# Zero-padded queries, stationary sample values and one-hot rows with the tokens innermost in a streaming encoder step

## What was changed

Both attentions load each half of q into a buffer of its own with the other half zero, so that the scores contract over all 128 partitions, with the whole of k. The padded sample queries become two buffers in the same way. In the sliding attention the sample tile's values take v as the stationary operand, with the 2 x 16 turned probabilities of a sequence moving; the result, transposed, is copied by ScalarE and turned back by two matmuls with the identity. In the retrieval `right` is stored as [second key, token], written in that order by VectorE and ScalarE, and read by TensorE with a step of 8 elements.

```diff
 # differential attention (the sliding one likewise)
-        q = [sb(f"q{s}", [P, N]) for s in range(2)]
+        q = [[sb(f"q{s}{m}", [P, N]) for m in range(2)] for s in range(2)]
-        qpad = sb("qpad", [P, NB * P + P])
+        qpad = [sb(f"qpad{m}", [P, NB * P + P]) for m in range(2)]
-                        (q[s][:, :], S["zt"][h, :, :]),
+                        (q[s][0][0:HALF, :], S["zt"][h, 0:HALF, :]),
+                        (q[s][1][HALF:P, :], S["zt"][h, HALF:P, :]),
...
+                for m in range(2):
+                    for s in range(2):
+                        dve.memset(q[s][m][HALF * (1 - m):HALF * (2 - m), :], 0.0).then_inc(constants, 1)
...
-                    dve.tensor_copy(diag(qpad[:, :]), q[s][:, TP:N].rearrange("p (b n) -> p b n", b=NB))
+                    for m in range(2):
+                        dve.tensor_copy(diag(qpad[m][:, :]), q[s][m][:, TP:N].rearrange("p (b n) -> p b n", b=NB))
...
-                                last = pe.matmul(sp_[m][:, 0:NKS], qpad[lo:lo + HALF, b * P:(b + 1) * P],
-                                                 ck[s][lo:lo + HALF, b, :], start=(b == 0), stop=(b == NB - 1))
+                                last = pe.matmul(sp_[m][:, 0:NKS], qpad[m][:, b * P:(b + 1) * P],
+                                                 ck[s][:, b, :], start=(b == 0), stop=(b == NB - 1))
...
-                            pe.matmul(sp_[m][:, c:c + w], q[s][lo:lo + HALF, i * P:(i + 1) * P],
-                                      k[s][lo:lo + HALF, c:c + w], start=True, stop=(c + w < width))
+                            pe.matmul(sp_[m][:, c:c + w], q[s][m][:, i * P:(i + 1) * P],
+                                      k[s][:, c:c + w], start=True, stop=(c + w < width))
 # sliding attention, sample tile
-        op = [ps(f"o{a}", [P, 2, HALF]) for a in range(2)]
+        obank = [ps(f"o{a}", [P, CW]) for a in range(2)]
+        op = [o[:, 0:P].rearrange("p (r e) -> p r e", r=2) for o in obank]
+        ot = [o[0:HALF, P:3 * P].rearrange("e (r n) -> e r n", r=2) for o in obank]
...
-                        for x in range(4):
-                            rows = P if x % 2 == 0 else TS
-                            last = act.activation(diag(wpad[0:rows, x, :]),
-                                                  tp[a][0:rows, x, :].rearrange("p (b n) -> p b n", b=NB), ACT.Copy)
-                        last.then_inc(t_copied, 1)
+                        old = wsm[:, :, :].rearrange("p (r c) n -> p c r n", c=2)
+                        new = tp[a][:, :, :].rearrange("p (r c) n -> p c r n", c=2)
+                        act.activation(old[:, 0, :, :], new[:, 0, :, :], ACT.Copy)
+                        act.activation(old[0:TS, 1, :, :], new[0:TS, 1, :, :], ACT.Copy).then_inc(t_copied, 1)
+                def copy_samples(j, s, i):
+                    a = (s * NT + i) % 2
+                    act.wait_ge(ot_ready, j + 1)
+                    act.activation(ots[:, :, :], ot[a], ACT.Copy).then_inc(ot_copied, 1)
...
                         for b in range(NB):
-                            pe.matmul(op[a][:, r, :], wpad[:, 2 * r, b * P:(b + 1) * P], cv[s][:, b, :],
-                                      start=(b == 0), stop=False)
-                            last = pe.matmul(op[a][:, r, :], wpad[0:TS, 2 * r + 1, b * P:(b + 1) * P], nv[s][:, b, :],
-                                             start=False, stop=(b == NB - 1))
+                            cols = slice(b * TS, (b + 1) * TS)
+                            pe.matmul(ot[a][:, :, cols], cv[s][:, b, :], w[:, 0, :, cols], start=True, stop=False)
+                            last = pe.matmul(ot[a][:, :, cols], nv[s][:, b, :], w[0:TS, 1, :, cols], start=False, stop=True)
+                        last.then_inc(ot_ready, 1)
+                        pe.wait_ge(ot_copied, j + 1)
+                        for r in range(2):
+                            last = pe.matmul(op[a][:, r, :], ots[:, r, :], K["ident"][0:HALF, 0:HALF], start=True, stop=True)
 # retrieval
-        right = [sb(f"right{r}", [P, OH, NKEY]) for r in range(2)]
+        right = [sb(f"right{r}", [P, NKEY, OH]) for r in range(2)]
-                        last = act.activation(right[r][:, n, :], bare[r][:, :, n], ACT.Copy, scale=gt[:, bass.ds(b * OH + n, 1)])
+                        last = act.activation(right[r][:, :, n], bare[r][:, :, n], ACT.Copy, scale=gt[:, bass.ds(b * OH + n, 1)])
-                        dve.tensor_tensor(right[r][:, 0:ON_DVE, :], bare[r][:, :, 0:ON_DVE].rearrange("p j n -> p n j"),
-                                          along(gt[:, bass.ds(b * OH, ON_DVE)], NKEY), ALU.mult).then_inc(left_ready, 1)
+                        dve.tensor_tensor(right[r][:, :, 0:ON_DVE], bare[r][:, :, 0:ON_DVE],
+                                          over(gt[:, bass.ds(b * OH, ON_DVE)], NKEY), ALU.mult).then_inc(left_ready, 1)
-                                                 right[r][:, n, :], start=True, stop=True)
+                                                 right[r][:, :, n], start=True, stop=True)
```

More of the change, by code:

```diff
@@ L487, in _ @@
             def _(pool):
-                pool.memset(qpad[:, :], 0.0).then_inc(constants, 1)
+                for m in range(2):
+                    pool.memset(qpad[m][:, :], 0.0).then_inc(constants, 1)
                 pool.memset(wpad[:, :, :], 0.0).then_inc(constants, 1)
@@ L497, in _ @@
                 act.sem_inc(t_copied, 2)
-                act.wait_ge(constants, 5)
+                act.wait_ge(constants, 10)
                 act.wait_ge(lam_sum, 1)
@@ L556, in _ @@
                                          op0=ALU.add, op1=ALU.subtract)
-                dve.wait_ge(constants, 5)
+                dve.wait_ge(constants, 10)
                 def maxima(h, s, i):
@@ L571, in samples @@
                     dve.drain()
-                    dve.wait_ge(loaded[s], (pair + 1) * 96)
-                    dve.tensor_copy(diag(qpad[:, :]), q[s][:, TP:N].rearrange("p (b n) -> p b n", b=NB))
+                    dve.wait_ge(loaded[s], (pair + 1) * 112)
+                    for m in range(2):
+                        dve.tensor_copy(diag(qpad[m][:, :]), q[s][m][:, TP:N].rearrange("p (b n) -> p b n", b=NB))
                     dve.tensor_copy(ck[s][:, :, PAST:NKS], k[s][:, TP:N].rearrange("p (b n) -> p b n", b=NB))\
@@ L612, in scores @@
                     for m in range(2):
-                        lo = HALF * m
                         pe.wait_ge(p_ready, 2 * n + m + 1)
@@ L664, in values @@
                     last.then_inc(o_ready, 1)
-                pe.wait_ge(constants, 5)
+                pe.wait_ge(constants, 10)
                 with pe.Fori(0, 2) as pair:
@@ L669, in _ @@
                         if x % NT == 0 and x < 2 * NT:
-                            pe.wait_ge(loaded[x // NT], (pair + 1) * 96)
+                            pe.wait_ge(loaded[x // NT], (pair + 1) * 112)
                         if x < 2 * NT:
@@ L694, in phase_window @@
         nv = [sb(f"nv{s}", [TS, NB, HALF]) for s in range(2)]
-        qpad = sb("qpad", [P, NB * P + P])
-        wpad = sb("wpad", [P, 4, NB * P + P])
+        qpad = [sb(f"qpad{m}", [P, NB * P + P]) for m in range(2)]
+        wsm = sb("wsm", [P, 4, P])
+        ots = sb("ots", [HALF, 2, P])
         sink = sb("sink", [P, 8])
@@ L719, in phase_window @@
         o_done = sem("win_o_done")
+        ot_ready, ot_copied = sem("win_ot_ready"), sem("win_ot_copied")
         new_rows = sem("win_new_rows")
@@ L731, in load @@
                     for dst, src in (
-                        (q[s][:, :], S["zt"][8 + j, :, :]),
+                        (q[s][0][0:HALF, :], S["zt"][8 + j, 0:HALF, :]),
+                        (q[s][1][HALF:P, :], S["zt"][8 + j, HALF:P, :]),
                         (k[s][:, :], S["skt"][j, :, :]),
@@ L755, in _ @@
             def _(pool):
-                pool.memset(qpad[:, :], 0.0).then_inc(constants, 1)
-                pool.memset(wpad[:, :, :], 0.0).then_inc(constants, 1)
+                for m in range(2):
+                    pool.memset(qpad[m][:, :], 0.0).then_inc(constants, 1)
                 pool.memset(far[:, :], FAR).then_inc(constants, 1)
@@ L766, in _ @@
                 act.sem_inc(t_copied, 2)
-                act.wait_ge(constants, 7)
+                act.wait_ge(constants, 11)
                 def exponents(j, s, i):
@@ L785, in copy_turned @@
                     else:
-                        for x in range(4):
-                            rows = P if x % 2 == 0 else TS
-                            last = act.activation(diag(wpad[0:rows, x, :]),
-                                                  tp[a][0:rows, x, :].rearrange("p (b n) -> p b n", b=NB), ACT.Copy)
-                        last.then_inc(t_copied, 1)
+                        old = wsm[:, :, :].rearrange("p (r c) n -> p c r n", c=2)
[6 more added lines that the diff above has]
+                    act.activation(ots[:, :, :], ot[a], ACT.Copy).then_inc(ot_copied, 1)
```

(46 more changed lines are left out.)

## The computation

```python
# differential attention, 4 heads, two maps m of 64 dims each, chunk-causal over the whole past
s = einsum('bqhmd,bkhmd->bhmqk', q, k) * 64 ** -0.5
p = softmax(where(visible, s, -inf))
w = p[:, :, 0] - lam * p[:, :, 1]
o = einsum('bhqk,bkhe->bqhe', w, v)
# sliding attention, 8 q heads on 2 kv heads, window 128, a learned sink in the denominator
m = maximum(max(s), sink); p = exp(s - m)
o = einsum('bchgqk,bckhd->bcqhgd', p / (sum(p) + exp(sink - m)), v)
# PEER retrieval: 16 of 16384 experts for each of 8 heads, i = key1 * 128 + key2, gates g
h = einsum('nd,nhkd->nhk', xb, u[idx])
y = einsum('nhk,nhkd->nd', gelu(h) * g, v[idx])
```

## The kernel as it stood

| what | value |
|---|---|
| median of 3 runs | 4710.93 us (4705.73 to 4713.45) |
| the profiled execution, its own time | 4725.71 us |
| its span | 4723.9 us |
| mean granted TensorE clock | 0.901 of full |
| PE / PEld / DVE / ACT / POOL busy | 4073.7 / 3397.3 / 2904.4 / 1430.2 / 974.5 us |
| differential attention, from the slices of 20 us | about 510 to 800 us |
| sliding attention | about 815 to 1110 us |
| retrieval with its spread of gates | about 1700 us to 2400 us |

### One profiled run, no edit

One profiled execution on the slowest core, in us unless ns is written; L12 is line 12 of the kernel. 1 busy time (PEld: TensorE's weight loads), 2 busy tenths in 40 slices (PEclk: granted clock), 3 DMA queues, 4 the chain that ended last, 5 costly groups with the idle time before them and its releaser, 6 DMA issues. The chain is left out here.

```text
span 4723.9 us, 60922 instructions
## 1 busy us (share of the span) xinstructions
PE 4073.7 (86%) x20035; PEld 3397.3 (72%) x20035; DVE 2904.4 (61%) x5514; ACT 1430.2 (30%) x2571; POOL 974.5 (21%) x810
## 2 busy tenths in 40 slices
PE   6999798998887875465534999999999999999996
PEld 5788555774445665454534999999999999999996
DVE  4300343221111209899895888888888888888887
ACT  3111132221111211444443333333333333333333
POOL 0000000000000000000002444444444444444442
PEclk9999687557998977888877999999999999999998
DMA  4322321002104010031116999999999999999995
GB/s 140 116 82 83 102 67 40 20 19 98 36 18 160 0 41 3 19 138 80 76 71 262 354 338 340 340 340 339 338 341 336 342 341 338 341 339 339 340 340 214
DMA packets 387757, 905.90 MB, mean 192 GB/s; under 512 B 41536, under 2 KB 184896, under 8 KB 386368
## 3 DMA queue, kind: packets, MB, share of 16 engines
q1 hardware_dynamic: 257568, 491.80, 28.7%
q0 software_dynamic: 110656, 403.62, 24.3%
q10 hardware_dynamic: 19440, 9.44, 0.7%
HBM read 815.62 MB, written 90.18 MB: 192 GB/s over the span
## 5 line engine op out<-in xcount | busy, mean ns | idle before, releaser
L1946 POOL DMA_INDIRECT exp_gu<-in_peer_u_rows,exp_gidx x384 | 479.8, 1249 | 1358.7 <-DMA exp_ggate<-s_ggate 815.6
L2077 PE MATMUL exp_h<-exp_xh,exp_uh 128*128 128x384 f32 x2048 | 687.9, 336 | 47.9 <-DVE exp_ul L1998 47.9
L2079 PE MATMUL exp_h<-exp_xh,exp_ul 128*128 128x384 f32 x2048 | 688.4, 336 | 0.0
L2078 PE MATMUL exp_h<-exp_xl,exp_uh 128*128 128x384 f32 x2048 | 686.9, 335 | 0.0
L2090 PE MATMUL exp_y<-exp_vh,exp_al 128*128 128x512 f32 x1536 | 602.7, 392 | 0.0
L2089 PE MATMUL exp_y<-exp_vl,exp_ah 128*128 128x512 f32 x1536 | 602.1, 392 | 0.0
L1952 POOL DMA_INDIRECT exp_gv<-in_peer_v,exp_gidx x384 | 473.0, 1232 | 610.3 <-DVE H L2013 527.9
L2088 PE MATMUL exp_y<-exp_vh,exp_ah 128*128 128x512 f32 x1536 | 597.3, 389 | 0.0
L1965 ACT ACTIVATE exp_gel<-exp_h 128x384 f32<-128x384 f32 x256 | 126.0, 492 | 1375.8 <-PE exp_h L2079 1375.8
L2013 DVE SCALAR_TENSOR_TENSOR H<-exp_gv,exp_coef,H 128x1024 f32<-128x1024 f32 x384 | 470.7, 1281 | 9.6
L2003 DVE CUSTOM_DVE_ANT_0 exp_gu<-exp_gu,exp_xg 128x1024 f32<-128x1024 f32 x384 | 449.6, 1221 | 0.0
(11 more groups left out here) (288 smaller groups left out, 6308.7 us busy)
## 6 DMA issues: line engine op xcount, KB each, us to landing
exp_u<-in_peer_u SPq DMA_DIRECT2D x256, 512.0 KB, 5.9
exp_v<-in_peer_v SPq DMA_DIRECT2D x256, 512.0 KB, 6.2
exp_w<-s_w SPq DMA_DIRECT2D x256, 192.0 KB, 6.4
out_z<-proj_zs SPq DMA_DIRECT2D x72, 256.0 KB, 2.0
proj_w<-in_w_in SPq DMA_DIRECT2D x16, 1024.0 KB, 5.5
merge_gates<-out_z SPq DMA_DIRECT2D x9, 1024.0 KB, 5.0
s_zt<-proj_zt ACTq DMA_DIRECT2D x27, 256.0 KB, 2.3
exp_gu<-in_peer_u_rows,exp_gidx POOLq DMA_INDIRECT x384, 6.3
```

The costliest lines, as they stand in the source:

```text
L1946: pool.indirect_dma_start(out=gu[i % 2][t][:, :], out_offset=None, in_=I["peer_u_rows"], in_offset=bass.IndirectOffsetOnAxis(ap=gidx[:, t, ...
L2077: pe.matmul(hp[s][:, 0:TC], uh[s][:, c, :], xh[k][:, c, :], start=(c == 0), stop=False)
L2078: pe.matmul(hp[s][:, 0:TC], uh[s][:, c, :], xl[k][:, c, :], start=False, stop=False)
L2079: last = pe.matmul(hp[s][:, 0:TC], ul[s][:, c, :], xh[k][:, c, :], start=False, stop=(c == KD - 1))
```

## Forecast, written ahead of the run

TensorE at half clock bounds the sliding attention and VectorE sets the one-hot loop's period; gains add: 4711 - 95 - 45 - 10 = 4561, put at 4575 us for a partly rising clock, 8 times in 10 between 4490 and 4670.

## On the chip

The edit saved 2.7% of the run time.

The changed kernel takes 4586.62 us in the median (4564.58 to 4605.81), the one before 4712.19 us (4705.73 to 4718.74); the ratio is 0.9732, 95% interval 0.9673 to 0.9791. The profiled execution took 4569.48 us with a span of 4567.7 us.

A forecast was written before the change was run, and what follows sets the result against it.

The forecast's parts named there:

- this mechanism: In the attentions: zero-padded q makes 64-row score matmuls 128 rows at the same columns, so TensorE's clock rises from 0.50.
- 45 us forecast from a higher clock: Differential attention: 280 us at a mean clock near 0.72 should give another 45 us.
- 95 us forecast, from 290 us to 195: Sliding attention: about 290 us of nearly pure TensorE time, full-clock floor 145, taken as 195 with waits: 95 us saved.
- waits for maxima and exponentials: Sliding attention: waits that lengthen the full-clock floor of 145 us to the 195 us taken.
- 30 us in all at half clock, within the 95: Sliding attention, samples' values: 18 matmuls replace 32 per head, some 7 us a head even at the slow clock.
- 10 us saved: Retrieval's one-hot loop: VectorE sets the period, its 1.53 us operation could take 0.92; 0.1 us saved of 96 batches.
- the doubling: One-hot loop: stepped reads double TensorE's 2.05 us to 4.1 and the batch to about 4.2, 72 us more.
- its way to slower: Clock stays at half, only the values' 30 us saved, one-hot loop 72 us longer: 4753 us; slower has chance 0.06.
- The forecast's own period: One-hot loop: VectorE's 0.69, 1.22 and 1.53 us follow one another, 3.44 us a batch.
- 14 us were held back: Whole kernel: the sum of 4561 us was raised to 4575 because the clock perhaps rises in part only.

## Looking back

### Why the prediction was right, and where its terms were off

The main cause of the 126 us: score matmuls on 128 rows instead of 64 raise TensorE's granted clock in the two attentions. With the changed kernel's scores put back on 64 rows, and all else kept, the clock of the differential attention fell from 0.94 to 0.76 and that of the sliding one, 0.58 to 0.77 in the profiles with 128 rows, to 0.50, and the kernel took 4666.65 us instead of 4586.62. So some 70 to 80 of the 126 us hang on the rows (80 between the two medians, 72 between their ratios to the kernel before). The rest is the sample tile's values with v stationary, some 50 us when they alone are changed, less some 10 us that the new one-hot rows cost.

The prediction had this mechanism: it set a slice of 20 us at half clock beside one at full clock, saw TensorE fully busy in both, and took the rows of the score matmuls for the difference. The runs bear the conclusion out, but those two slices do not show it. In the one at full clock (700 to 720 us) 13.9 of the 20 us go to score matmuls on 64 rows; in the one at half clock (860 to 880) 5.6 do, and 9.9 go to the sample tile's values. The slice at full clock even holds 6.79 us of nothing else (start, length, engine, line), at a clock of 1.00 throughout:

```profile
710.68 6.79 PE L620 MATMUL diff_s<-diff_ck,diff_qpad 64*128 64x272 f32 x32
```

So matmuls on 64 rows can run at full clock, and what the rows change is how much of the attention is granted it. That the prediction came to the right mechanism from these rows was in part luck.

The Trainium skill's page "TensorE: Matmul & The Clock Gate", Part 1, says that the array's clock is halved by default and that activity releases it. The traces agree on the two levels, slices at 0.50 and at 1.00. Being busy was not enough here: an engine busy for 273.6 of 277.6 us stayed at 0.50. In the differential attention rows of zeros went with the same clock as rows of data: 0.93 with real numbers in place of the zeros, where 0.94 stood with them.

- **Differential attention, 45 us forecast from a higher clock.** It saved 56 us, 287.1 to 231.1; every profile with 128 rows has 231 to 232 us. The mechanism was right; the clock came to 0.94 from 0.73.
- **Sliding attention, 95 us forecast, from 290 us to 195.** The stretch before was 277.6 us. Four profiles of the same sliding code, three with zeros and one with data in their place, took 160.6, 187.6, 202.1 and 201.4 us at clocks of 0.77, 0.64, 0.58 and 0.58: savings of 75 to 117 us. The forecast took a stretch at full clock, lengthened by waits for maxima and exponentials. This step failed: TensorE hardly waits (153.3 of 160.6 us busy), and the clock is full in parts only, in more of them in one execution than in another. The saving was near by luck, as the parts at half clock took about as long as the waits were to take. The 41 us between the shortest and the longest of these stretches would account for the spread of the changed kernel's runs, 4564.58 to 4605.81; only one of those runs has a profile, so this is not shown.
- **The samples' values with v stationary, 30 us in all at half clock, within the 95.** This term was too small: as the only change it took 51.9 us from the sliding attention with the clock still at 0.51, and 51 us from the kernel (ratio 0.9893). The forecast priced every record at a slice's mean of 0.27 us. The old ones, of 64 columns, had 0.34 us of busy time each and the new ones, of 32, 0.20; 87.5 us became 29.9, with the turning back, and 1.9 of waiting.
- **One-hot rows, 10 us saved.** This step failed, in sign: the retrieval takes 816.9 us instead of 803.6, some 10 us over all profiles. The part on VectorE held: gating six tokens fell from 1.53 to 0.95 us. But the forecast let TensorE's stepped read grow without a size, took a batch 0.1 us shorter all the same, and kept the doubling for its way to slower. A record took 237 ns instead of 128, 1.85 times as long; TensorE became the bound at 3.74 us a batch, where 3.63 stood before, and VectorE's `left` waits for it. (The forecast's own period was the sum of VectorE's three operations, 3.44 us, without the waits between them.) With neighbouring elements read from the same buffer instead (elements that belong to other tokens), and all writes as they are, a record is back at 128 ns, a batch at 3.0 to 3.2 us, the retrieval at 755.2 us and the kernel at 4537.89 us. So the layout would be worth about 50 us to the retrieval without the step, and the step takes 62.

The trace of the kernel before held a figure near the price: ScalarE's write in steps of 512 bytes takes 1.96 us for two times 512 elements, 1.91 ns an element, and TensorE's stepped read came to 237 ns for 128 columns, 1.85 ns. That the two have one cause is not shown; the engines and the steps differ. The Trainium skill's page "SBUF — State Buffer", Specifications (TRN2), states 16-byte lines, with a penalty for each access that crosses to a new one. The trace agrees: the 32-byte step cost TensorE 109 ns a record, and VectorE's gating, which no longer reads `bare` in steps of 16 bytes, takes 0.58 us less (its writes changed with it, so that the share of the read is not shown).

By phases: the sliding attention's 95 us lie within the 75 to 117 us measured, the differential attention was 11 us under, the one-hot loop some 20 us over, and 14 us were held back for a clock that rises in part only. The 4575 us forecast lie 12 us under the median because these partly cancel; that closeness is luck.

### What to carry to other kernels

Where TensorE is busy throughout but its granted clock stands at half, look at how many rows its matmuls use before counting matmuls: contracting over 128 rows with zeros in one operand cost no columns here and was worth some 70 to 80 us. A layout that spares one engine a step can hand the step to another: here VectorE gained 0.58 us a batch and TensorE lost 109 ns on each of 16 records. Give the step a price on the engine that gets it, from the stepped operations in the trace if there is nothing nearer, and ask which engine is then the longest. Where a phase's clock varies between executions, compare the stretches and not only the whole times.

### What the runs showed that was not expected

The clock of the sliding attention with 128 rows is not the same from one execution to the next: the same instructions ran at a mean of 0.77, 0.64 and 0.58. In the changed kernel the stretch from 780 to 800 us is at 1.00 and that from 880 to 900 at 0.50, with TensorE busy for 20.00 us in both.

In slices of 1 us the falls have a place and the returns do not. The stretch makes four passes, one for each pair of heads, and each ends with the sample tile. In all five profiles with 128 rows (the four of the same code and the padded q alone) the clock falls once a pass, within 5 us of the start of the sample tile's values. In the four of the same code it comes back 7, 14 and 34 us later in the changed kernel, and 35 to 45 us later in the other three, while TensorE does the tiles of the next pass. Whether the sample tile's short matmuls make it fall, and what decides when it returns, was not tried.
